# Gate and up products by one level of Strassen, with the tokens in two halves

**Profile.** How to read it: one execution, slowest core, us unless ns; L and a number is a source line. 1 busy time by engine, 2 the same in 40 slices (tenths; PEclk the granted TensorE clock), 3 DMA queues, 4 the chain that set the end, 5 groups by cost and what they waited for, 6 DMA issues and landing times.

```text
span 1258.8 us, 20669 instructions; the slowest of 8 cores (1248.6 to 1258.8 us)
## 1 busy us (share of the span) xinstructions
PE 1182.5 (94%) x6691; PEld 632.0 (50%) x6800; DVE 606.7 (48%) x946; ACT 275.8 (22%) x654; POOL 154.8 (12%) x285
## 2 busy tenths in 40 slices
PE   5798999999999999959999879999999999999996
PEld 5544445444454454447677654444545445445454
DVE  2554334343443445846676645444434334334475
ACT  3321111111111113425454431111111111111233
POOL 3211000000000001232434321000000000000011
PEclk8799999999999999989999989999999999999998
DMA  8629505006004015491021237230500500500122
GB/s 191 202 42 143 115 1 94 8 1 101 1 1 75 1 28 107 70 158 18 18 32 21 54 75 136 37 65 1 101 1 1 100 2 9 92 1 1 51 118 118
DMA packets 71284, 75.23 MB, mean 60 GB/s; under 512 B 45584, under 2 KB 45840, under 8 KB 71184
## 3 DMA queue, kind: packets, MB, share of 16 engines
q0 software_dynamic: 20880, 41.03, 19.6%
q1 hardware_dynamic: 50160, 32.69, 10.2%
q10 hardware_dynamic: 144, 0.20, 0.0%
HBM read 94.15 MB, written 10.03 MB: 83 GB/s over the span
## 4 chain that ended last, share of the span: by engine, by line
PE 85%; DMA 5%; issue 4%; DVE 3%; POOL 2%; ACT 1%; DVEq 0%; ACTq 0%; POOLq 0%; SPq 0%
PE ps L1088 50%; PE ps L1105 23%; PE ps L1136 6%; PE ps L1177 3%; PE ps L1152 3%; DMA ring<-ffn_up 1%; DMA xres<-xp 1%; DVE xres L963 1%; DMA ring<-w_in 1%; DVE tbuf L990 1%; POOL scr L784 1%; DMA ring<-ffn_gate 1%; DVE hp L943 1%; DMA hT<-hp 0%; ACT junk L827 0%
## 5 line engine op out<-in xcount | busy, mean ns | idle before, releaser
L1088 PE MATMUL ps<-hT,ring 128*128 128x512 bf16 (+2 forms) x3618 | 683.4, 341 | 14.9 <-ACT scr L838 4.7
L1088 PEld LDWEIGHTS ps<-hT,ring 128*128 128x128 bf16 x3680 | 336.4, 99 | 345.9 <-issue 16.0
L958 DVE TENSOR_TENSOR scr<-scr,ps 128x512 bf16<-128x512 f32 (+2 forms) x230 | 135.2, 588 | 480.6 <-PE ps L1088 469.8
L1105 PE MATMUL ps<-ring,scr 128*128 128x512 bf16 x1450 | 351.5, 379 | 7.3 <-DVE xres L963 4.6
L963 DVE SCALAR_TENSOR_TENSOR xres<-ps,xres 128x512 f32<-128x512 f32 x406 | 276.2, 690 | 56.1 <-PE ps L1105 43.1
L838 ACT ACTIVATE scr<-ps 128x512 f32<-128x512 f32 (+2 forms) x230 | 118.8, 517 | 795.7 <-PE ps L1088 791.0
L1105 PEld LDWEIGHTS ps<-ring,scr 128*128 128x128 bf16 x1488 | 142.9, 98 | 171.5 <-issue 13.1
L1136 PE MATMUL ps<-hT,ring 128*128 128x256 bf16 (+1 forms) x864 | 95.4, 269 | 3.8 <-ACT scr L856 2.4
L1136 PEld LDWEIGHTS ps<-hT,ring 128*128 128x128 bf16 x864 | 81.2, 99 | 16.3 <-issue 5.2
L827 ACT ACTIVATE junk<-xres 128x1024 bf16<-128x1024 f32 x67 | 70.6, 1054 | 60.8 <-DVE xres L963 30.8
L690 POOL DMA_DIRECT2D ring<-ffn_gate x14 | 10.2, 732 | 496.9 <-PE ps L1088 412.3
(11 more groups left out here) (70 smaller groups left out, 304.7 us busy)
## 6 DMA issues: line engine op xcount, KB each, us to landing
ring<-ffn_gate POOLq DMA_DIRECT2D x9, 1024.0 KB, 9.1
ring<-ffn_up POOLq DMA_DIRECT2D x9, 1024.0 KB, 14.4
ring<-ffn_down POOLq DMA_DIRECT2D x9, 1024.0 KB, 8.3
xres<-xp SPq DMA_DIRECT2D x16, 512.0 KB, 9.7
yp<-xres SPq DMA_DIRECT2D x16, 512.0 KB, 2.6
ring<-w_in POOLq DMA_DIRECT2D x4, 1024.0 KB, 10.7
ring<-w_out POOLq DMA_DIRECT2D x2, 1024.0 KB, 19.8
gbc<-norm_ffn SPq DMA_DIRECT2D x2, 512.0 KB, 14.4
```

The source lines that it names most:

```text
L958: e.tensor_tensor(out=aT[:, u.buf, u.jj, u.off:u.off + u.N], in0=sg[:, u.n % 2, 0:u.N], in1=ps[2 + u.n % 2][:, 0:u.N], op=ALU.mult).then_i ...
L1088: ins = e.matmul(ps[bank][:, 0:u.N], lhsT=ring_gu(s)[:, off + u.jj, kc, :], rhs=hT[:, kc, u.tok0:u.tok0 + u.N], start=(kc == 0), stop=(kc ...
L1105: ins = e.matmul(ps[bank_of[u]][:, 0:512], lhsT=aT[:, u.buf, jj, u.ti * 128:(u.ti + 1) * 128], rhs=ring_dn(s)[:, off + jj, u.dh * 512:(u.d ...
```

**Starting point.**

| | before |
|---|---|
| median time | 1261.76 us |
| time of the profiled execution | 1260.34 us |
| its span | 1258.8 us |
| spans of the 8 cores | 1248.6 to 1258.8 us |
| PE busy | 1182.5 us (94%) |
| DVE busy | 606.7 us (48%) |
| ACT busy | 275.8 us (22%) |
| POOL busy | 154.8 us (12%) |
| granted clock, mean over the span | 0.978 |
| HBM read | 94.15 MB |

**Task.**

```python
def rmsnorm(x, g):
    xf = x.astype(jnp.float32)
    inv = lax.rsqrt(jnp.mean(xf * xf, axis=-1, keepdims=True) + EPS)
    return (xf * inv).astype(x.dtype) * g

def swiglu(h, w_gate, w_up, w_down):
    return (jax.nn.silu(h @ w_gate) * (h @ w_up)) @ w_down

def layer_step(x, conv_hist, pool_hist, p0, ...):
    x = x + 0.5 * swiglu(rmsnorm(x, norm_ffn1), ffn1_gate, ffn1_up, ffn1_down)
    h = rmsnorm(x, norm_mix)
    proj = h @ w_in  # (B,T,IN_DIM)
    ...
    conv_out, new_conv = short_conv(gc * u, conv_hist, conv_w)
    y_conv = gb * conv_out
    y_pool, new_pool = multi_scale_pool(p, pool_hist, p0, pool_w, pool_scale)
    x = x + jnp.concatenate([y_conv, y_pool], axis=-1) @ w_out
    x = x + 0.5 * swiglu(rmsnorm(x, norm_ffn2), ffn2_gate, ffn2_up, ffn2_down)
    return rmsnorm(x, norm_final), new_conv, new_pool
```

**Change tried.** The chunks are taken in pairs, 11 for each layer, and the tokens in two halves: tiles 0 to 7, then tiles 8 to 15 with the samples. A pass P is one pair on one half, 44 in all. Passes 0, 11, 22, 33 and 43 do the 64 plain matmuls of 512 columns. The other 39 treat gate and up each as a 2 x 2 block product (2 chunks, 2 halves of the contraction, 2 groups of 512 tokens) and form it by seven products of 4 matmuls instead of eight. The block sums of the weights (W_SUM, five for each matrix and pass) are made on GpSimd for gate and on VectorE for up, in place in the ring. The token sums (TC, five for each half) are made on VectorE, two of them in place in hT. The copies, sums and differences of the products are on ScalarE, GpSimd and VectorE. The samples (SG) keep all their columns and are done once for each pair. The down products gather over blocks of two or three pairs. All weights of a layer are read once for each half. Mixer buffers are moved into shared storage; the mixer's first convolution units stand between the last downs of the first layer; and the buffers for normed tiles (NHP) go from 4 to 2. In strassen(), "dn()" is a place where the next down units are put. The diff, cut to its core:

```diff
-BLOCKS = {1: [[0, 1, 2], [3, 4, 5, 6], [7, 8, 9, 10], [11, 12, 13, 14], [15, 16, 17, 18], [19, 20, 21]],
-          2: [[0, 1], [2, 3, 4, 5], [6, 7, 8, 9], [10, 11, 12, 13], [14, 15, 16, 17], [18, 19, 20, 21]]}
-NRING = 6
-NHP = 4
-PE_TILES = 10
-GROUPS = [(g * 512, 512, [4 * g + i for i in range(4)]) for g in range(4)] + [(TP, TS, [16])]
-LAST_GROUPS = [(0, 512, [0, 1, 2, 3]), (512, 512, [4, 5, 6, 7]), (1024, 512, [8, 9, 10, 11]),
-               (1536, 256, [12, 13]), (1792, 256, [14, 15]), (TP, TS, [16])]
+NPAIR = 11
+STANDARD = frozenset((0, 11, 22, 33, 43))
+BLOCKS = [[0, 1], [2, 3, 4], [5, 6, 7], [8, 9, 10]]
+NHP = 2
...
+    def strassen(self, P, downs, at, steps, sums):
+        h = P // NPAIR
+        downs = list(downs)
+        at = list(at)
+        out = []
+        def put(*us):
+            out.extend(us)
+        def dn():
+            for _ in range(at.pop(0)):
+                if downs:
+                    out.append(downs.pop(0))
+        def sum_of(mat, *ks):
+            out.extend((WC, P + 1, mat, k) for k in ks if k in sums)
+        put((PR, P, 0, 4), (PR, P, 0, 3))
+        dn()
+        put((PR, P, 0, 1))
+        dn()
+        put(*self.tail)
+        sum_of(0, 5, 2)
+        dn()
+        put((PR, P, 0, 5), (VV, P, 0))
+        put(*self.load(P + 2, "g"))
+        sum_of(1, 5, 2, 1)
+        if P == 21:
+            put((LM, "i0"), (LM, "i1"))
+        dn()
+        put((PR, P, 0, 2))
+        put(*steps[1:])
+        if h % 2 and P % NPAIR == 1:
+            put((TC, h, 5))
+        dn()
+        put((PR, P, 1, 4), (PR, P, 1, 3))
+        dn()
+        sum_of(0, 1, 7, 6)
+        put((PR, P, 1, 1))
+        dn()
+        put((PR, P, 0, 6), (PR, P, 0, 7), (VC, P, 0, 22), (VC, P, 0, 11))
+        dn()
+        put((PR, P, 1, 5), (VV, P, 1))
+        put(*self.load(P + 2, "u"))
+        sum_of(1, 7, 6)
+        put(*steps[:1])
+        dn()
+        put((PR, P, 1, 2), (MU, P, 12), (MU, P, 21))
+        dn()
+        if h % 2:
+            put((SG, P))
+        dn()
+        put(*downs)
+        self.tail = [(PR, P, 1, 6), (PR, P, 1, 7), (VC, P, 1, 22), (VC, P, 1, 11)]
+        self.add(*out)
+    def load(self, P, pch):
+        if P > 43 or P in (22, 23) or (P, pch) == (2, "g"):
+            return []
+        return [(LW, P, pch)]
+    def first_pair(self, h, downs):
+        P = NPAIR * h
+        tok = 128 * pass_tiles(h)[0]
+        gu = [(GU, P, jj, tok + 512 * k, 512) for k in range(2) for jj in range(2)]
+        tail, self.tail = self.tail, []
+        d = [downs[2 * k:2 * k + 2] for k in range(4)]
+        w = [[(WC, P + 1, mat, k) for mat in range(2)] for k in (5, 2, 1, 7, 6)]
+        if P:
+            self.add(gu[0], *tail, gu[1], (TC, h, 0), *d[0], (TC, h, 2), *w[0], (TC, h, 4))
+            self.add(gu[2], *w[1], *d[1], (TC, h, 1), *w[2], gu[3], (TC, h, 3), *w[3], *w[4])
         else:
...
+            self.add(*w[0], *w[1], *w[2], *w[3], *w[4])
+        self.add(*d[2])
+        if h % 2:
+            self.add((SG, P))
+        self.add(*d[3])
+        if P == 0:
+            self.add((LW, 2, "u"), (LW, 0, "d"), (LW, 1, "d"), (LW, 2, "d"), (LW, 3, "d"), (LD, 8))
+        else:
+            self.add(*self.load(P + 2, "g"), *self.load(P + 2, "u"))
+        return downs[8:]
...
+        B = NPAIR * h
+        downs = self.pending
+        for p in range(NPAIR):
+            P = B + p
+            if P == 43:
+                self.finish()
+                return
+            if p == 0:
+                downs = self.first_pair(h, downs)
             else:
...
+                begin = [b for b in BLOCKS if b[-1] == p - 1]
+                more = p == 1 or not begin
+                if begin:
+                    downs = self.downs(h, begin[0])
+                    n = 7 + h % 2
+                    now, downs = downs[:n], downs[n:]
+                    at = (0, 0, 0, 0, h % 2, 1, 1, 1, 1, 1, 2)
+                else:
+                    now, downs = downs, []
+                    at = (1, 1, 1, 1, 1, 1, 1, 1, 9, 0, 0)
+                sums = (5, 2, 1, 7, 6) if P + 1 not in STANDARD else (5, 2) if P == 42 else ()
+                self.strassen(P, now, at, self.steps(h, p), sums)
+                if h == 0 and p < 9:
+                    self.add((LD, 8 + p))
+                if P == 20:
+                    self.add((LM, "early"))
+        self.pending = self.downs(h, BLOCKS[-1])
...
+    def downs(self, h, pairs):
+        blk = tuple(11 * h + p for p in pairs)
+        tiles = pass_tiles(h)
+        tiles = tiles[8:] + tiles[:8]
+        return [(DN, blk, tt, dh) for tt in tiles for dh in range(2)] + [
+            (LW, P + 4, "d") for P in blk if P + 4 <= 43 and P + 4 not in (22, 23, 24, 25)]
...
+    def slot_no(P, mat):
+        return (2 * P + mat) % 5 if P < 22 else (2 * (P - 23) + mat) % 5
+    def w_base(P, mat):
+        return (10 + 2 * mat) * 1024 if P == 22 else 3584 * slot_no(P, mat)
+    def raw(P, mat):
+        return W[:, w_base(P, mat):w_base(P, mat) + 2048].rearrange("p (j k f) -> p j k f", j=2, k=8)
+    def blkw(P, mat, k):
+        return W[:, w_base(P, mat) + 512 * k:w_base(P, mat) + 512 * (k + 1)]
+    def wd(P):
+        return W[:, 18432 + 2048 * (P % 4):18432 + 2048 * (P % 4 + 1)].rearrange("p (j d) -> p j d", j=2)
+    W_OF = {1: 4, 2: 5, 3: 0, 4: 3, 5: 6, 6: 2, 7: 1}
+    W_SUM = {1: (0, 3, ALU.add, 4), 2: (2, 3, ALU.add, 5), 5: (0, 1, ALU.add, 6), 6: (0, 2, ALU.subtract, 2),
+             7: (3, 1, ALU.subtract, 1)}
+    W_ORDER = (5, 2, 1, 7, 6)
+    def tok_blk(h, k, half):
+        t0 = 128 * pass_tiles(h)[0] + 512 * half
+        return hT[:, 4 * k:4 * k + 4, t0:t0 + 512]
+    def rhs_of(h, m):
+        if m in (1, 6, 7):
+            return tx[:, (1, 6, 7).index(m), :, :]
+        return {2: tok_blk(h, 0, 0), 3: tok_blk(h, 0, 1), 4: tok_blk(h, 1, 0), 5: tok_blk(h, 1, 1)}[m]
...
+                elif type(u) is PR and u.m == 3:
+                    q = plan.seq_of[u.P, u.mat]
+                    s3, s4 = scratch(u.P, u.mat)
+                    e.wait_ge(a_copy, 2 * q + 2)
+                    e.tensor_tensor(out=s3, in0=s3, in1=s4, op=ALU.add).then_inc(p_w, 1)
+                elif type(u) is VC and u.mat == 1:
+                    S = plan.seq_of[u.P, 1] // 2
+                    k = 2 * S + (1 if u.x == 22 else 2)
+                    j, t0 = (1, 512) if u.x == 22 else (0, 0)
+                    e.wait_ge(a_s11, k)
+                    e.wait_ge(v_c, 2 * (2 * S + 1) + (1 if u.x == 22 else 2))
+                    e.tensor_tensor(out=aT[:, u.P % 4, j, t0:t0 + 512], in0=scratch(u.P, 0)[u.x == 22],
+                                    in1=scratch(u.P, 1)[u.x == 22], op=ALU.mult).then_inc(p_mc, 1)
+                elif type(u) is WC and u.mat == 0:
+                    a, b, op, o = W_SUM[u.k]
+                    wait_raw(e, u.P, 0)
+                    if u.k in (6, 7):
+                        e.wait_ge(p_wc, WC_NO[u.P, 0, 2 if u.k == 6 else 5])
+                    e.tensor_tensor(out=blkw(u.P, 0, o), in0=blkw(u.P, 0, a), in1=blkw(u.P, 0, b),
+                                    op=op).then_inc(p_wc, 1)
...
+                elif type(u) is PR and u.m in (3, 4):
+                    q = plan.seq_of[u.P, u.mat]
+                    S = q // 2
+                    e.wait_ge(s_prod, products[u.P, u.mat, u.m])
+                    if u.mat == 0 and S >= 2:
+                        e.wait_ge(p_mc, 2 * (S - 2) + 2)
+                    elif u.mat == 1 and S >= 1:
+                        e.wait_ge(p_mc, 2 * (S - 1) + 2)
+                    if u.P in (23, 24):
+                        e.wait_ge(q_st[3], 16)
+                        e.wait_ge(v_mix, LASTMIX)
+                    e.activation(out=scratch(u.P, u.mat)[u.m - 3], in_=ps[2 * u.mat + u.m - 3][:, :],
+                                 func=AF.Copy).then_inc(a_copy, 1)
+                elif type(u) is PR and u.mat == 0 and u.m in (5, 2):
+                    S = plan.seq_of[u.P, 0] // 2
+                    x = 0 if u.m == 5 else 1
+                    e.wait_ge(s_prod, products[u.P, 0, u.m])
+                    if S:
+                        e.wait_ge(v_mp, 2 * (S - 1) + x + 1)
+                    if standard_before:
+                        e.wait_ge(v_mul, standard_before)
+                    e.activation(out=sbuf(4 + x), in_=ps[x][:, :], func=AF.Silu).then_inc(a_s12, 1)
+                    if x:
+                        strassen_before = 2 * S + 2
+                elif type(u) is VC and u.mat == 0:
+                    q = plan.seq_of[u.P, 0]
+                    buf = scratch(u.P, 0)[u.x == 22]
+                    e.wait_ge(v_c, 2 * q + (1 if u.x == 22 else 2))
+                    e.activation(out=buf, in_=buf, func=AF.Silu).then_inc(a_s11, 1)
...
+                        out, in0, in1, op = ((tx[:, 0, :, :], b11, b22, ALU.add), (tx[:, 1, :, :], b11, b12, ALU.add),
+                                             (tx[:, 2, :, :], b21, b22, ALU.add), (b12, b12, b22, ALU.subtract),
```

(169 more changed lines are left out.)

951 lines of the change are left out of this document (527 added, 424 removed).

**Predicted.** The prediction took TensorE to bound the feed-forward layers, so columns taken from it are time if other engines keep up. Its sum was 1262 - 71 + 12 + 7 + 12 - 6 = 1216 us, range 1194 to 1248.

**Outcome.** Slower: a run takes 2.1% more time than it did.

The kernel after took 1288.94 us (median of 4 runs) against 1261.2 us: 27.7 us more, where 46 us less had been forecast. The ratio is 1.0209, with a 95% interval of 1.0183 to 1.0235. The profiled execution took 1290.14 us, its slowest core 1288.4 us.

The account below looks back on a forecast made before the run.

Parts of the forecast that it names:

- Removed matmuls, 71 us: Gate and up matmuls: 39 of 44 pair passes do 56 products of 512 columns instead of 64; 312 fewer save 71 us.
- VectorE's work "about 9 us" a pair at 0.69 us a pass: Added VectorE work per pair: eight passes of 512 and five weight sums, about 9 us at 0.69 us each.
- both fit on average: VectorE's 13 to 14 us and GpSimd's added work were claimed to fit on average in a pair of 18 to 20 us.
- the estimated 1.05 us: GpSimd's nine passes of 512 per pair: 1.05 us each, 9.5 us a pair, with 3 us of load issues and roots.
- Round trips in passes with few downs, 12 us: Four pairs of each half lack downs to hide product to copy, add and next product: 12 us lost.
- Start 12 us later: At the start only one pair can run until eight tiles and their sums are ready: 12 us later.
- Token sums, 7 us: Token sums, five passes of 2048 at each half, cost about 7 us in the three later halves.
- Weights read twice fit: Weights are read twice; with DMA at 0.37 from 100 to 300 us before, this was claimed to fit.
- the mixer's order gains 6 us: Around 560 us the mixer now runs between the last downs: 6 us back.
- The strongest way to the other side, 1290 us: GpSimd's passes slow to 1.8 us beside fuller VectorE, products wait on weight sums: about 1290 us; chance of slower 0.10.

**Why the prediction was wrong.**

The main cause of the outcome: GpSimd's wide adds and multiplies hold up those VectorE passes that have both operands in SBUF, and the change gives both engines many such passes at the same places. A weight sum of VectorE took 418 ns alone and 1357 ns when it met GpSimd, at times over 5 us; the steps that TensorE needs stood behind it. With plain copies in place of the transposing DMAs, which left the time as it was (1285 and 1295 us), moving the gate's 197 weight sums from GpSimd to VectorE, nothing else, took the kernel to 1232.6 us. Giving GpSimd 165 adds back whose results nothing uses took it to 1298 us, and there VectorE never waited for GpSimd's own step in the products' chain. The Trainium skill states this rule in "SBUF — State Buffer", section "Who interferes with whom": a VectorE instruction with two SBUF inputs contends with a GpSimd instruction that reads SBUF, and one with at most one SBUF input, outside the modes that use two ports, doesn't. The traces agree with both halves: the VectorE passes with an operand in PSUM stayed at 0.67 to 0.69 us.

Point by point:

- *Removed matmuls, 71 us.* Right in kind. TensorE's steady rate (0.86 us for four matmuls of 512 columns) makes the 312 worth 67 us, and at full clock its busy time is 61 us less than before. With the sums on GpSimd cut to 8 columns cores 4 to 7 ended at 1200 to 1210 us, against 1232 to 1247 us with all passes plain, so some 36 us of it can be had once that meeting is mostly gone.
- *VectorE's work "about 9 us" a pair at 0.69 us a pass, and "both fit on average".* This is the step that failed. It added up the work of a pair for each engine (13 to 14 us for VectorE, 12 to 13 us for GpSimd) and held it against the pair's 18 to 20 us. The busy shares did stay below full (65% and 51%), and the sum by averages was not far off. But each engine's passes were priced as if the other stood still, and only the mean load was held against TensorE's time, not what stands in front of a product's step in VectorE's queue. A weight sum alone is cheaper than forecast (0.42 us); meeting GpSimd, it is three times as dear, and three of them in a row took up to 8.55 us. GpSimd's passes took 1.24 to 1.31 us, not the estimated 1.05 us.
- *Round trips in passes with few downs, 12 us.* The place was mostly right, the size was not. On the slowest core 12 stops of over 4 us came to 73 us in the feed-forward layers after 70 us; in the 9 us before nine of them no down product ran. About 12 us of them are waits for down weights and 5 us belong to the start of the second layer. With the gate sums on VectorE, 4 such stops of 21 us in all were left, and those before the sample products, of 6 to 8 us, were at most 2.6 us.
- *The clock.* No term of the sum had it. With each of these stops came a stretch at half the clock (1.2 instead of 2.4 GHz), which reached 3 to 6 us into the work behind it; the mean fell from 0.978 to 0.952 on the slowest core. That lengthened TensorE's busy time by 24 us more than in the kernel before, beside the 67 us for which it stood still longer. The run with the gate sums on VectorE had 0.974 on its slowest core. So a stop cost clearly more than its own length.
- *Start 12 us later.* Too much. TensorE had done 77.5 us of work by 100 us in the kernel before and 72.7 us after, and a stop of 8.0 us behind VectorE is in that difference.
- *Token sums, 7 us.* Not measured by itself: the run with all passes plain leaves them out together with the rest of Strassen. TensorE waited directly for them for 0.7 us in all.
- *Weights read twice fit; the mixer's order gains 6 us.* Right as a whole: with all passes plain, which keeps both, the kernel took 1248.4 us, 13 us under the kernel before. On the way into the mixer TensorE stopped twice in the kernel before, 5.4 us each (once for the mixer's weights), and once in the kernel after, for 5.9 us, so the 6 us are likely; how the 13 us split between down blocks, mixer and halves was not tried.
- *The strongest way to the other side, 1290 us.* It named the right pair of engines and hit the time, but with the roles exchanged: GpSimd's passes were to slow down to 1.8 us and bind by their sum. They took 1.24 to 1.31 us; VectorE was the one held up. Its own working doesn't give its number either: passes of 16 us with 3 us of issues and roots are 19 us, not the stated 21 us, and 39 pairs at 3 us more are 117 us, which would end near 1333 us. So the time was hit by luck. It was given 1 chance in 10.

What stays open: how much of the 13 us belongs to which part, and how much the remaining GpSimd passes (the adds and multiplies of product copies, 200 us) still cost. The gate sums at 701 ns and the norm passes at 1435 ns, in the run that has all sums on VectorE, say that it isn't nothing.

**What to carry to other kernels.**

Before work is put on GpSimd to relieve VectorE, look at where both read: passes of VectorE with all operands in SBUF and wide GpSimd passes that read SBUF should be priced as one queue, the times added and not laid side by side. Here the "relief" of 197 passes cost over 50 us, and doing them on the fuller engine was the faster way. When a chain hands work from TensorE through VectorE and back, price the longest thing that can stand in front of its step, and put the clock that a stop takes down with it into the sum.

**What the runs showed of the hardware that was not expected.**

The loser can miss its turn between two instructions of the other. In the kernel after a norm pass of 1.27 us took 6.22 us beside four GpSimd adds in a row, and ended only after them; a weight sum of 0.41 us took 3.87 us while three GpSimd passes went by. Eight of the 51 norm passes took over 2 us, 40.4 us in all, and eight of the 197 weight sums, 32.7 us. The Trainium skill ("SBUF — State Buffer", "Who interferes with whom") says that the pair of SBUF ports that VectorE and GpSimd share is an exclusive lock, and that issue order decides who blocks. The trace agrees that one side stands still rather than shares, but not on the order: six of these eight norm passes are recorded as starting 0.4 to 0.55 us before GpSimd's first add, while GpSimd issued a load, and were held up even so, over up to four of its instructions in a row. (Start times of GpSimd are rough, and no run was made for this.) GpSimd's own passes lost little: its weight sums took 1147 ns where they met no VectorE pass with all operands in SBUF and 1297 ns where they did. The norm passes of the kernel before show none of this (1279 ns, the slowest 1285 ns): the 21 of them that met a GpSimd instruction met only load issues and adds of one column.
